# A two-layer encoder trunk: the second half of its last MLP with tokens on the partitions

## The diff under test

1. In the `w2` groups of the last MLP the activations are stationary (128 channels x 128 tokens, high and low) and the weights move, 512 columns at a time: `hi*wh`, `lo*wh`, `hi*wl` for each 128-channel tile and each of two token blocks. A group fills two banks, tokens on the partitions.
2. Ahead of each of the first four such groups TensorE transposes the group's part of the residual, 8 blocks of 128x128, with an identity that is loaded at the start. ScalarE copies them to `rows`, which takes the place of `h`.
3. The final norm works on rows: ScalarE's Square sums along the free axis, the gain is loaded as a 1 MB tile and multiplied in by GpSimd for the first three groups; the last group's first token block ends 4 slabs' products ahead of its second.
4. In layer 1's mixer the gate groups (every third) use 256 tokens and two products in place of 258 and three; 1/rms is multiplied into the convolution's output, not into the gate.

```diff
+        eye = sb("eye", [P, P])
+        row_acc = sb("row_acc", [P, 2, M])
+        row_pre = sb("row_pre", [P, 2, 2])
+        row_rstd = sb("row_rstd", [P, 2, 2])
+
+
+
+        rows = h[:, :, :].rearrange("p k l -> p (k l)")[:, 0:2 * D].rearrange("p (g b c) -> p g b c", g=M, b=2)
+        gain_row = conv_in[:, :, :].rearrange("p m l -> p (m l)")[:, 0:D]
+        row_scratch = sq4[:, :, :].rearrange("p m l -> p (m l)")
 
...
+
+        def last_of(t, tile):
+            runs = t[:, tile, FROM1:2 * L - FROM1].rearrange("p (s l) -> p s l", s=2)
+            return runs[:, :, FROM2 - FROM1:]
+
         def quad(g):
             return slice(M * g, M * g + M)
+
+        def row_cols(g):
+            return slice(COLS * g, COLS * g + COLS)
 
...
-            for n in range(KT // 2):
-
-                sp.wait_ge(normed, 2 * n + 2)
-                sp.dma_start(out[:, 2 * n:2 * n + 2, :], h[:, 2 * n:2 * n + 2, FROM2:]).then_inc(stored, 16)
-            sp.wait_ge(stored, 16 * (KT // 2))
+            for b in range(2):
+                for n, g in enumerate((0, 2, 1, 3)):
+                    sp.wait_ge(rows_act if g < 2 else rows_dve, 2 * b + g % 2 + 1)
+                    sp.dma_start(out[:, b, row_cols(g)], rows[:, g, b, :]).then_inc(stored, 16)
+            sp.wait_ge(stored, 16 * 2 * M)
 
 
...
-            sum_squares(4, FROM2, quarters=3)
+            pool.wait_ge(short_tap, 3 * KT)
+            pool.dma_start(gain_row, final_gain).then_inc(row_gain_landed, 16)
+            pool.wait_ge(row_gain_landed, 16)
+            for g in range(M - 1):
+                pool.wait_ge(row_squared, 2 * g + 2)
+                pool.tensor_tensor(rows[:, g, :, :], rows[:, g, :, :],
+                                   gain_row[:, row_cols(g)].unsqueeze(1).broadcast_to([P, 2, COLS]),
+                                   ALU.mult).then_inc(row_gained, 1)
 
 
...
+                both = bank[:, 0:2 * n] if len(v[1].shape) == 2 else \
+                    bank[:, 0:2 * n].rearrange("p (s l) -> p s l", s=2)
+                pe.matmul(both, w[0], v[1], start=start, stop=False)
                 return pe.matmul(bank[:, 0:n], w[1], v[0], start=False, stop=stop)
 
...
-                            if 2 * (L - lo) <= COLS:
+                            if last_tokens:
+                                both = last_of(moving, k)
+                                last = wide_product(banks[:, M * parity + m, :], w,
+                                                    (both[:, 0, :], both), start, stop)
+                            elif 2 * (L - lo) <= COLS:
                                 last = wide_product(banks[:, M * parity + m, :], w,
                                                     (high_of(moving, k, lo), both_of(moving, k, lo)),
                                                     start, stop)
...
-            def final_total():
-
-                pe.wait_ge(ssum_ready, 2 * 4 + 2)
-                pe.wait_ge(banks_free, G_END - 1)
-                pe.matmul(banks[:, 0, 0:N2], ones[:, :], ssum[:, 0, FROM2:], start=True, stop=False)
-                for m in range(M):
-                    pe.wait_ge(tail_sq, m + 1)
-                    last = pe.matmul(banks[:, 0, 0:N2], ones[:, :], sq4[:, m, FROM2:],
-                                     start=False, stop=m == M - 1)
-                last.then_inc(total_ready, 1)
+            def turn(g, index, parity):
+
+                pe.wait_ge(banks_free, index - 1)
+                for b in range(2):
+                    for i in range(M):
+                        last = pe.transpose(banks[:, M * parity + 2 + b, P * i:P * i + P],
+                                            h[:, M * g + i, FROM2 + P * b:FROM2 + P * b + P], eye[:, :])
+                last.then_inc(turned, 1)
+
+            def row_products(slab, slot, s, b, parity):
+
+                for t in range(SLAB_K):
+                    k = SLAB_K * s + t
+                    dst = banks[:, M * parity + b, :]
+                    tok = slice(P * b, P * b + P)
+                    hi, lo_ = high_of(hid, k, FROM2)[:, tok], low_of_tile(hid, k, FROM2)[:, tok]
+                    pe.matmul(dst, hi, wh[:, slot, t, :], start=k == 0, stop=False)
+                    pe.matmul(dst, lo_, wh[:, slot, t, :], start=False, stop=False)
+                    last = pe.matmul(dst, hi, wl[:, slot, t, :], start=False, stop=k == KT - 1)
+                return last
+
+            def row_group(slab0, index, parity, ready=None):
+
+                pe.wait_ge(banks_free, index - 1)
+                for s in range(SLABS):
+                    pe.wait_ge(low_ready, slab0 + (s + 1))
+                    if ready:
+                        ready(s)
+                    for b in range(2):
+                        last = row_products(slab0 + s, s % RING, s, b, parity)
+                    last.then_inc(slab_used, 1)
+
+            def last_row_group(slab0, index, parity):
+
+                pe.wait_ge(banks_free, index - 1)
+                for s in range(RING):
+                    pe.wait_ge(low_ready, slab0 + (s + 1))
+                    for b in range(2):
+                        last = row_products(slab0 + s, s % RING, s, b, parity)
+                    last.then_inc(slab_used, 1)
+                for b in range(2):
+                    for s in range(RING, SLABS):
+                        if b == 0:
+                            pe.wait_ge(low_ready, slab0 + (s + 1))
+                        last = row_products(slab0 + s, s % RING, s, b, parity)
+                    last.then_inc(row_block, 1)
 
...
+            def row_mlp(slab0, index0, norm, lo, hid0):
+
+                def inputs(q):
+                    with pe.Fori(0, 2) as i:
+                        for par_ in range(2):
+                            group(q * SQ + i * (2 * SLABS) + (slab0 + SLABS * par_),
+                                  q * GQ + i * 2 + (index0 + par_), par_, xs, lo)
+
+                def outputs(q, groups):
+                    for g in groups:
+                        row_group(q * SQ + (slab0 + SQ // 2 + SLABS * g),
+                                  q * GQ + (index0 + GQ // 2 + g), g % 2,
+                                  ready=lambda s: s % 2 == 0 and pe.wait_ge(
+                                      hid_ready, q * 4 + (hid0 + s // 2 + 1)))
+
+                x_phase(slab0, index0, 2, norm, lo)
+                pe.wait_ge(eye_landed, 16)
+                for g in range(M):
+                    turn(g, index0 + GQ // 2 + g, g % 2)
+                    outputs(0, (g,))
+                with pe.Fori(1, QUARTERS - 1) as q:
+                    inputs(q)
+                    outputs(q, range(M))
+                inputs(QUARTERS - 1)
+                outputs(QUARTERS - 1, range(M - 1))
+                last_row_group(S_END - SLABS, G_END - 1, 1)
+
...
-            x_phase(S_C_IN, G_C_IN, 6, 2, FROM1)
+            x_phase(S_C_IN, G_C_IN, 1, 2, FROM1)
+            group(S_C_IN + 2 * SLABS, G_C_IN + 2, 0, xs, FROM1, last_tokens=True)
+            for g in range(3, 12):
+                group(S_C_IN + g * SLABS, G_C_IN + g, g % 2, xs, FROM1, last_tokens=g % 3 == 2)
             hid_phase(S_C_OUT, G_C_OUT, 2, FROM2,
                       lambda s: s % 2 == 0 and pe.wait_ge(gated_ready, s // 2 + 1))
-            mlp(S_MLP1, G_MLP1, 3, FROM2, QUARTERS * 4)
-            final_total()
+            row_mlp(S_MLP1, G_MLP1, 3, FROM2, QUARTERS * 4)
...
-            def split_gated(j):
+            def split_gated(j, slab_end, index):
+                act.wait_ge(slab_used, slab_end)
+                act.wait_ge(short_ready, j + 1)
+                act.activation(act4[:, :, FROM2:], psum(index % 2, N2, N2), ACT.Copy).then_inc(gate_low, 1)
                 act.wait_ge(y_ready, j + 1)
                 act.activation(high_of(hid, quad(j), FROM2), short_out, ACT.Copy).then_inc(y_high, 1)
+
+            def copy_turned(g, parity):
+
+                act.wait_ge(turned, g + 1)
+                act.activation(rows[:, g, :, :], banks[:, M * parity + 2:M * parity + 4, :],
+                               ACT.Copy).then_inc(turned_copied, 1)
+
+            def row_square(g, b):
+
+                act.activation(row_scratch[:, COLS * b:COLS * b + COLS], rows[:, g, b, :], ACT.Square,
+                               accum_out=row_acc[:, b, g:g + 1]).then_inc(row_squared, 1)
 
...
-                                square(4, g - 5, next_lo)
-
-                                act.wait_ge(squared, 4 * (KT // M) + g - 4)
-                                for t in range(M * (g - 5), M * (g - 4)):
-                                    act.activation(h[:, t, next_lo:], h[:, t, next_lo:], ACT.Copy,
-                                                   scale=gain(4, t)).then_inc(scaled, 1)
+                                for b in range(2):
+                                    row_square(g - 5, b)
                         slabs(s0, SLABS * g + E, SLABS * g + SLABS)
+                        if first and norm == 3 and g >= 4:
```

(130 more changed lines are left out.)

## The computation

```python
# h: (272 tokens = 16 meta + 256, D = 2048), float32
def rms_norm(x, g):
    return x * lax.rsqrt(jnp.mean(x * x, axis=-1, keepdims=True) + EPS) * g

def odd_mixer(xn, w_in, conv_w, w_out):             # short gated conv
    gb, gc, hin = jnp.split(xn @ w_in, 3, axis=-1)  # gb is the gate
    return (gb * depthwise_conv3(gc * hin, conv_w)) @ w_out

# layer 0: FNet + conformer mixer, MLP; layer 1: odd_mixer, MLP
for layer in range(2):
    h = h + mixer[layer](rms_norm(h, norm_mix_g[layer]))
    h = h + jnp.square(jax.nn.relu(rms_norm(h, norm_mlp_g[layer]) @ w1[layer])) @ w2[layer]  # 2048 -> 8192 -> 2048
out = rms_norm(h, norm_final_g)[16:]
```

## Where the time went without the edit

| | |
|---|---|
| three runs, us | 2110.62, 2110.75, 2123.32; median 2110.75 |
| profiled execution, us | 2122.71 (span 2120.7) |
| PE busy | 2096.5 us, 99% |
| DVE busy / ACT busy | 1280.9 us, 60% / 926.1 us, 44% |
| DMA | 383.91 MB, 181 GB/s over the span |
| granted TensorE clock | 0.998 |
| chain that ended last | PE 96%, DVE 2%, ACT 1% |

### Its profile

One profiled execution on the slowest core, in us unless ns is written; L12 is line 12 of the kernel. 1 busy time (PEld: TensorE's weight loads), 2 busy tenths in 40 slices (PEclk: granted clock), 3 DMA queues, 4 the chain that ended last, 5 costly groups with the idle time before them and its releaser, 6 DMA issues.

```text
span 2120.7 us, 36370 instructions
## 1 busy us (share of the span) xinstructions
PE 2096.5 (99%) x15226; PEld 1985.8 (94%) x15226; DVE 1280.9 (60%) x1300; ACT 926.1 (44%) x965; POOL 66.1 (3%) x40
## 2 busy tenths in 40 slices
PE   8999999999999999999999999999999999999997
PEld 8999999999999999999999999888888888888886
DVE  8999975545544554556566556665555555555555
ACT  6434554434434443444433334445335434434443
POOL 1001020000000000000100000010000000000001
PEclk9999999999999999999999999999999999999999
DMA  7542455555555555554554554554554554555552
GB/s 281 182 156 104 170 185 180 184 190 181 179 184 190 180 178 183 190 181 176 184 190 178 185 180 177 198 183 176 197 186 175 197 189 176 189 195 176 188 190 79
DMA packets 55336, 383.91 MB, mean 181 GB/s; under 512 B 6176, under 2 KB 8224, under 8 KB 9312
## 3 DMA queue, kind: packets, MB, share of 16 engines
q1 hardware_dynamic: 54880, 381.84, 50.5%
q0 software_dynamic: 240, 1.02, 0.1%
q10 hardware_dynamic: 144, 0.04, 0.0%
HBM read 380.78 MB, written 2.10 MB: 181 GB/s over the span
## 4 chain that ended last, share of the span: by engine, by line
PE 96%; DVE 2%; ACT 1%; issue 0%; DMA 0%; DVEq 0%; SPq 0%
PE banks L314 25%; PE banks L308 19%; PE banks L306 19%; PE banks L307 19%; PE banks L315 13%; DVE wl L800 1%; ACT wh L523 0%; DVE h L828 0%; ACT xs L540 0%; DMA raw<-weights 0%; DVE ssum L939 0%; DVE h L1153 0%; DVE h L1159 0%; PE banks L441 0%; ACT sq L550 0%
## 5 line engine op out<-in xcount | busy, mean ns | idle before, releaser
L800 DVE TENSOR_TENSOR wl<-raw,wh 128x1024 fp32r<-128x1024 f32 x720 | 892.0, 1249 | 727.4 <-ACT wh L523 726.5
L523 ACT ACTIVATE wh<-raw 128x1024 fp32r<-128x1024 f32 x720 | 753.0, 1057 | 976.9 <-PE banks L308 610.2
L306 PE MATMUL banks<-xs,wh 128*128 128x258 f32 (+1 forms) x2176 | 618.2, 284 | 10.0 <-DVE wl L800 10.0
L308 PE MATMUL banks<-xs,wl 128*128 128x258 f32 (+1 forms) x2176 | 621.1, 285 | 0.0
L307 PE MATMUL banks<-xs,wh 128*128 128x258 f32 (+1 forms) x2176 | 614.2, 282 | 0.0
L314 PE MATMUL banks<-hid,wh 128*128 128x512 f32 x1280 | 452.5, 399 | 0.0
L306 PEld LDWEIGHTS banks<-xs,wh 128*128 128x128 f32 x2176 | 412.3, 189 | 10.3 <-issue 8.5
L307 PEld LDWEIGHTS banks<-xs,wh 128*128 128x128 f32 x2176 | 411.2, 189 | 0.1
L308 PEld LDWEIGHTS banks<-xs,wl 128*128 128x128 f32 x2176 | 409.6, 188 | 0.0
L308 PE MATMUL banks<-hid,wl 128*128 128x258 f32 x1280 | 363.9, 284 | 0.0
L306 PE MATMUL banks<-hid,wh 128*128 128x258 f32 x1280 | 361.9, 283 | 1.4 <-DVE hid L844 1.4
(11 more groups left out here) (103 smaller groups left out, 779.9 us busy)
## 6 DMA issues: line engine op xcount, KB each, us to landing
raw<-weights SPq DMA_DIRECT2D x359, 1024.0 KB, 4.8
out<-h SPq DMA_DIRECT2D x8, 256.0 KB, 2.7
h<-x SPq DMA_DIRECT2D x3, 544.0 KB, 10.5
raw<-weights SPq DMA_DIRECT2D x2, 512.0 KB, 5.8
conv<-dft_seq POOLq DMA_DIRECT2D x1, 580.5 KB, 12.6
h<-x SPq DMA_DIRECT2D x2, 272.0 KB, 4.1
act<-dft_ch POOLq DMA_DIRECT2D x1, 258.0 KB, 8.4
par<-params POOLq DMA_DIRECT2D x1, 160.0 KB, 6.6
```

The source lines that it names most:

```text
L306: pe.matmul(dst, w[0], v[0], start=start, stop=False)
L308: return pe.matmul(dst, w[1], v[0], start=False, stop=stop)
L523: act.activation(wh[:, j % RING, :, :], src.rearrange("p (t c) -> p t c", t=SLAB_K), ACT.Copy).then_inc(high_ready, 1)
L800: dve.tensor_tensor(wl[:, j % RING, :, :], src.rearrange("p (t c) -> p t c", t=SLAB_K), wh[:, j % RING, :, :].bitcast(F32), ALU.subtract). ...
```

## A guess before measuring

The prediction took TensorE to bound the kernel wherever the change acts: 2110.75 - 1 (gate groups) + 6 (transposes) - 9 (tail) = 2107 us, range 2098 to 2114.

## Measured

About level: a run takes 0.48% less time than it did.

| | before | after |
|---|---|---|
| median, us | 2110.76 | 2101.00 |
| range, us | 2109.74 to 2123.32 | 2100.36 to 2102.20 |
| ratio, 95% interval | | 0.9952 (0.9936 to 0.9968) |
| profiled execution, us (span) | 2122.71 (2120.7) | 2100.91 (2098.7) |
| PE busy, us | 2096.5 | 2079.5 |

The change saves 9.8 us, 0.46%. The kernel before has executions near 2110 us and others near 2123 us, and its profile on record is of the second kind, so its span must not be set against that of after without a correction. One later execution of the kernel before took 7292.68 us, and no comparison here uses it.

What follows compares the result with a forecast made beforehand.

Steps and rivals of the forecast that it cites:

- That TensorE bounds the changed stretches: In the first and last MLP TensorE is busy without a gap at full granted clock, so its own time counts.
- The tail, forecast -9: Behind the last product: 15.3 us before, 6.5 us left after the change, 3.1 of it the store; -9 us.
- Its pace goes by columns: TensorE's products cost 0.46 ns a column, hardly anything per instruction; the sixteen changed `w2` groups keep their 22.6 us.
- The forecast's two rates: TensorE: three 258-column products in 0.357 us, a 512 and a 256 in 0.353 us; 0.46 ns a column both times.
- The gate groups, forecast -1: Four gate groups go from 64 x 0.357 to 64 x 0.353 us on TensorE; -1 us in all.
- The transposes, forecast +6: 32 new transposes in TensorE's stream add 3.5 us at one pass each to 7 us at two; +6 us taken.

## Afterwards

### Why the time came out as it did, and where the forecast went wrong

**The main cause.** The kernel became 9.8 us faster mainly because the tail behind the last product shrank from 15.2 to 7.3 us, 7.9 us less; the gate groups with the projection behind them gave 3.6 more (3.3 us when the gate alone was changed). What the change did inside the last MLP nearly cancels: 3.5 us for the transposes, 6.8 us won in the `w2` groups, 5.0 lost again in the `w1` groups. The sum is -7.9 - 3.6 + 3.5 - 6.8 + 5.0 = -9.8 us. The 9.8 us are counted from the kernel before's median, which lies with its quicker executions near 2110 us; against those near 2123 us the change saves some 22 us.

**That TensorE bounds the changed stretches: right.** It is busy for the whole of every window read in the last MLP, before and after. Of the chain that ended last after the change TensorE holds 97%, and VectorE and ScalarE, which come in at the first stages and the tail, 1% each.

**The tail, forecast -9: right in mechanism, 1 us too large.** Row form makes root and reciprocal one column (0.29 and 0.16 us, where the reciprocal of 256 columns took 1.75), replaces the products by ones with a sum that ScalarE makes while squaring, and leaves a quarter of the channels of one token block to add. The forecast had 6.5 us. The stretch from the last VectorE operation to the end was 4.1 us (2094.6 to 2098.7), not the 3.1 of before: the last store's issue ended 1.5 us after that operation (2096.1), where before it was 0.4 us, for the four stores of the last token block are issued one behind the other, from the end of ScalarE's first scaling (2094.2) on. With both token blocks ending together the kernel took 2103.4 us: some 2 us of the gain are the early end of one block.

**"Its pace goes by columns": the step that failed.** The forecast found 0.46 ns a column for three products of 258 and for a pair of 512 and 256, and concluded that 96 products of 512 cost what 64 pairs did. Each product has a part of its own on top. At granted clock 1.0 a product of 512 columns took 0.68/3 us = 227 ns, and one of 256 took 0.72/6 us = 120 ns when the `w2` products were cut in two. So 256 columns more cost 107 ns, 0.417 each, which is one period of 2.4 GHz, and 13 ns are left for each product. A pair of 512 and 256 would then take 320 + 2 x 13.3 = 346.7 ns, which is its quicker pace. The cut kernel took 24.7 us more; 20 of them are this part, paid by 92 more products in each of sixteen groups, and 5.7 are a stop of TensorE with a slower clock behind it, seen once in its profile and not explained. The forecast's two rates agreed by chance, because the profile read ran its pairs at 0.353 us; in another execution of the same kernel they took 0.347, which is 0.45 ns a column and not 0.46. So the `w2` groups went from 64 x 0.347 = 22.2 to 96 x 0.227 = 21.8 us, 1.7 less each quarter, 6.8 in all, not zero: 128 products became 96. The Trainium skill (TensorE: Matmul & The Clock Gate, "Wait — 56ns, not 53.3ns?") has such a part in its rule, columns over 2.4 GHz plus about 2.5 ns for each product. This trace agrees that there is one; for its fp32r products it is 13 ns, and the measurement decides.

**The gate groups, forecast -1: the same step, mis-sized.** Two products in place of three save a fixed part for every weight tile: 358 ns became 347, of which 2.5 ns are the six columns fewer, and four groups gave 2.9 us.

**The transposes, forecast +6: mis-sized.** The forecast ranged from one pass to two for each float32 transpose and leaned to two; the trace has one each, 0.11 us apart, so 32 cost 3.5 us.

**What the forecast did not have: a second pace for the same products.** The pair of 512 and 256 columns runs at 0.347 or at 0.353 us at one granted clock. The kernel before has both: an execution of 2110.5 us ran nearly all of the last MLP at 0.347, one of 2122.7 us ran it at 0.353 (2048 pairs times 0.0065 us are 13 us; the two spans differ by 12.3). The changed kernel ran quarter 0 at 0.347 and the `w1` groups of quarters 1 to 3 at 0.353: 3 x 1.7 = 5 us. It is not the loops of TensorE's program, for with these quarters written out it kept the pace and took 2102.3 us. Over the five kernels with `w2` groups in row form, the slower pace came in 14 of the 15 `w1` stretches behind such groups; but it also came in quarter 0 of one of them, ahead of every row group, and throughout the last MLP in the 2122.7 us execution of the kernel before, which has none. The one quick stretch followed the 4.1 us stop of TensorE. What sets the pace stays open; that row groups bring it about is an association, not shown. The split in time went with it: of 46 executions of the kernel before 13 took about 2123 us, while of the 43 of the five kernels with row groups none stood apart like that, and each kernel's lie within 5.4 us.

**The total.** 2107 us was forecast and 2101.0 came, within the range. That it came so close is partly luck: the forecast put both the `w2` and the `w1` groups at no change, and their -6.8 and +5.0 us nearly cancel, by a pace that it did not know of. The gate groups and the transposes missed by 2.6 and 2.5 us towards too slow a kernel, the tail by 1.1 towards too fast a one.

### What to carry to other kernels

Where TensorE is busy without a gap, count products as well as columns: here a form with fewer and wider products won at equal columns, 0.4 us in a group of 22 (0.8 against the slower pace). Where one profile of several executions is read, compare its time with the median first; 12 us of its time belonged to that execution, and another of the same program ran without them. The norm at the end of this kernel cost 7.3 us in place of 15.2 once the reduced axis was the free one and half the rows were finished ahead of the rest.

### What the runs showed of the hardware

- Identical pairs of fp32r products (512 and 256 columns) at granted clock 1.0 ran at one of two paces, 0.3467 or 0.3533 us a pair. The quicker comes in two patterns: 230 and 117 ns, or 231 and 233 in turn with 112 and 118. In the slower the 512 column product takes 233, 241 and 236 ns in turn, with 113 to 120 ns for the other. A pace lasted for tens to hundreds of microseconds and changed at or near a group's boundary.
- Products of 512 columns with activations stationary and weights moving had one pace in every profile, 226 to 227 ns; cut in two they took 120 ns on average. The two give 0.417 ns a column and 13.3 ns a product, and the quicker pair fits that (320 + 2 x 13.3 = 346.7 ns); three products of 258 columns took 358 ns, 12 ns each on top.
- A transposing product of 128x128 float32 is recorded once, 272 ns long, 109 ns after the one before; a float32 product by ones of 256 columns is recorded as two passes that start 0.21 us apart.
- Behind one stop of TensorE of 4.1 us the granted clock was 0.66 from 1751 to 1756 us, and 1.00 from 1760 on.
